# Scaling on GpSimd and a low-rank stage by pieces of tokens, at the opening of a recurrent layer

### Which function is being tuned?

```python
def rwkv7_mix(x, shift_prev, wkv0, mu, w_in, w0, w1, w2, a0, a1, a2, ...):
    x_prev = jnp.concatenate([shift_prev[:, None].astype(x.dtype), x[:, :-1]], axis=1)
    xx = x_prev - x
    xm = x[None] + xx[None] * mu[:, None, None, :]
    xr, xw, xk, xv, xa, xg = xm[0], xm[1], xm[2], xm[3], xm[4], xm[5]
    rkvg = jnp.einsum('jbtd,jde->jbte', jnp.stack([xr, xk, xv, xg]), w_in)
    w_log = -jax.nn.softplus(-(w0 + jnp.tanh(xw @ w1) @ w2)) - 0.5
    decay = jnp.exp(-jnp.exp(w_log.astype(F32)))
    a = jax.nn.sigmoid(a0 + (xa @ a1) @ a2)
    ...
```

### What does the change do?

GpSimd makes ten of the twelve scalings of n = 0 to 3 (all but the first two, which stay with ScalarE), each instruction awaited before the next; VectorE makes none of them. The second low-rank maps and the sigmoids of a piece of tokens follow its hidden rows at once, before the hidden rows of the next piece, in banks 4 to 7. The tanh becomes 2 sigmoid(2x) - 1, in two instructions. The r and k projections of items 0 and 1 wait for the last hidden rows' evictions instead of for sigmoids. The order of stores and loads of `ea` follows the new order.

```diff
         ps = [c.enter_context(nc.psum_tensor(f"ri_ps{i}", [P, AW], F32)) for i in range(NB)]
         ps_r, ps_k, ps_n, ps_M, ps_b = ps[0:2], ps[2:4], ps[4], ps[5], ps[6]
 
-        none = sb("none", [BLK, BLK])
+        none, minus = sb("none", [BLK, BLK]), sb("minus", [P, 1])
+        twice_d = sem("twice_d")
         zero_d, none_out = sem("zero_d"), sem("none_out")
         eye_in, first_in, first_d = sem("eye_in"), sem("first_in"), sem("first_d")
         c_in, sh_in, ws_in = sem("c_in"), sem("sh_in"), sem("ws_in")
...
         order = [(2 * k + i, q) for k in range(2) for q in range(3) for i in range(2)] + [(n, q) for n in (4, 5) for q in range(3)]
         mixed = {nq: 8 * (i + 1) for i, nq in enumerate(order)}
         SUB = 2 + 2 * (BLK - 1)
+        BY_ACT = 2
 
         def item(x):
             return x // 3, x % 3
+
+        def low_item(u):
+
+            return u % PAIRS, u // PAIRS
+
+        def low_rank(x):
+
+            ct, q = item(x)
+            return q * PAIRS + ct
 
         def corner_step(i):
 
...
             def load_ea(x):
                 ct, q = item(x)
                 lo, wd = PIECES[q]
-                sp.wait_ge(lo_out[x % 4], 16 * (x // 4 + 1))
+                sp.wait_ge(lo_out[low_rank(x) % 4], 16 * (low_rank(x) // 4 + 1))
                 sp.dma_start(ea[:, x % 3, :, 0:wd], g["ea"][:, ct * P:(ct + 1) * P, lo:lo + wd].rearrange("i p n -> p i n")).then_inc(ea_in[x % 3], 16)
 
             load_rk(0)
...
             sp.dma_start(g["p_shift"], g["x1"][T - 1:T]).then_inc(shift_out, 16)
             sp.dma_start(g["s_shift"], g["x1"][T:TA]).then_inc(shift_out, 16)
             for u in range(ITEMS):
-                ct, q = item(u)
+                ct, q = low_item(u)
                 lo, wd = PIECES[q]
                 sp.wait_ge(lo_ev, 2 * u + 2)
                 sp.dma_start(g["ea"][:, ct * P:(ct + 1) * P, lo:lo + wd].rearrange("i p n -> p i n"), lst[:, u % 4, :, 0:wd]).then_inc(lo_out[u % 4], 16)
-                if u in (2, 3, 4):
-                    load_ea(u - 2)
+                if u % PAIRS == 3:
+                    load_ea(q)
             for x in range(ITEMS + 3):
                 if 1 <= x and x + 2 < ITEMS:
 
...
             pe.wait_ge(turned_v, NT + 2)
             pe.wait_ge(turned_a, NT + 2)
             pe.wait_ge(ws_in, 64)
+            pe.wait_ge(c_in, 16 * NC)
             for q, (lo, wd) in enumerate(PIECES):
                 for j in range(2):
                     pe.wait_ge(xm_d, mixed[(j, q)])
...
                     for j in range(2):
                         last = nc.tensor.matmul(ps[q][half(j), 0:wd], w1[:, j, kd], xm[j][:, kd, lo:lo + wd], start=(kd == 0), stop=(kd == KD - 1))
                 last.then_inc(hid_mm, 1)
-            pe.wait_ge(hid_ev, 6)
-            pe.wait_ge(c_in, 16 * NC)
-            for u in range(ITEMS):
-                ct, q = item(u)
-                lo, wd = PIECES[q]
-                if u >= 4:
-                    pe.wait_ge(lo_ev, 2 * (u - 3))
-                for j in range(2):
-                    last = nc.tensor.matmul(ps[(2 * u + j) % NB][:, 0:wd], w2[half(j), ct * P:(ct + 1) * P], hid[half(j), lo:lo + wd], start=True, stop=True)
-                last.then_inc(lo_mm, 1)
+                pe.wait_ge(hid_ev, 2 * (q + 1))
+                for u in range(q * PAIRS, (q + 1) * PAIRS):
+                    ct = u % PAIRS
+                    if u >= 2:
+                        pe.wait_ge(lo_ev, 2 * (u - 1))
+                    for j in range(2):
+                        last = nc.tensor.matmul(ps[4 + (2 * u + j) % 4][:, 0:wd], w2[half(j), ct * P:(ct + 1) * P], hid[half(j), lo:lo + wd], start=True, stop=True)
+                    last.then_inc(lo_mm, 1)
 
             def project(out, i, x):
                 ct, q = item(x)
...
                     if x >= 2:
                         pe.wait_ge(r_ev, x - 1)
                     else:
-                        pe.wait_ge(lo_ev, 2 * (ITEMS - 3))
+                        pe.wait_ge(hid_ev, 6)
                     project(ps_r[x % 2], 0, x).then_inc(r_mm, 1)
                 if 0 <= y < ITEMS:
                     pe.wait_ge(sq_d, y + 1)
-                    pe.wait_ge(nrm_d, y) if y else pe.wait_ge(lo_ev, 2 * (ITEMS - 1))
+                    pe.wait_ge(nrm_d, y) if y else pe.wait_ge(lo_ev, 2 * ITEMS)
                     wd = PIECES[item(y)[1]][1]
                     nc.tensor.matmul(ps_n[:, 0:wd], same, sq[:, 0:wd], start=True, stop=True).then_inc(n_mm, 1)
                 if x == ITEMS:
...
                     if x >= 2:
                         pe.wait_ge(sq_d, x - 1)
                     else:
-                        pe.wait_ge(lo_ev, 2 * (ITEMS - 2))
+                        pe.wait_ge(hid_ev, 6)
                     project(ps_k[x % 2], 1, x).then_inc(k_mm, 1)
                 if z >= 0:
                     q = item(z)[1]
...
             for t in range(NT + 2):
                 act.wait_ge(tr, 2 * t + 2)
                 nc.scalar.copy(*turned_half(t, 1)).then_inc(turned_a, 1)
-            for n, q in order[0:6]:
+            for n, q in order[0:BY_ACT]:
                 scale(n, q)
             act.wait_ge(c_in, 16 * NC)
+            act.wait_ge(zero_d, 3)
             for q, (lo, wd) in enumerate(PIECES):
                 act.wait_ge(hid_mm, q + 1)
-                nc.scalar.activation(hid[half(0), lo:lo + wd], ps[q][half(0), 0:wd], ACT.Tanh).then_inc(hid_ev, 1)
+                nc.scalar.activation(hid[half(0), lo:lo + wd], ps[q][half(0), 0:wd], ACT.Sigmoid, scale=2.0).then_inc(twice_d, 1)
                 nc.scalar.activation(hid[half(1), lo:lo + wd], ps[q][half(1), 0:wd], ACT.Copy).then_inc(hid_ev, 1)
-            for u in range(ITEMS):
-                ct, q = item(u)
-                wd = PIECES[q][1]
-                act.wait_ge(lo_mm, u + 1)
-                if u >= 4:
-                    act.wait_ge(lo_out[u % 4], 16 * (u // 4))
-                for i in range(2):
-                    nc.scalar.activation(lst[:, u % 4, i, 0:wd], ps[(2 * u + i) % NB][:, 0:wd], ACT.Sigmoid, bias=cols[:, i, ct:ct + 1]).then_inc(lo_ev, 1)
+                act.wait_ge(twice_d, q + 1)
+                nc.scalar.activation(hid[half(0), lo:lo + wd], hid[half(0), lo:lo + wd], ACT.Identity, scale=2.0, bias=minus[half(0)]).then_inc(hid_ev, 1)
+                for u in range(q * PAIRS, (q + 1) * PAIRS):
+                    ct = u % PAIRS
+                    act.wait_ge(lo_mm, u + 1)
+                    if u >= 4:
+                        act.wait_ge(lo_out[u % 4], 16 * (u // 4))
+                    for i in range(2):
+                        nc.scalar.activation(lst[:, u % 4, i, 0:wd], ps[4 + (2 * u + i) % 4][:, 0:wd], ACT.Sigmoid, bias=cols[:, i, ct:ct + 1]).then_inc(lo_ev, 1)
 
             for x in range(ITEMS + 2):
                 ct, q = item(x)
...
 
             nc.gpsimd.memset(xT[:, :, 0:1], 0.0).then_inc(zero_d, 1)
             nc.gpsimd.memset(none[:], 0.0).then_inc(zero_d, 1)
+            nc.gpsimd.memset(minus[:], -1.0).then_inc(zero_d, 1)
+            pool.wait_ge(zero_d, 3)
+            pool.wait_ge(turned_v, NT + 2)
+            pool.wait_ge(turned_a, NT + 2)
+            pool.wait_ge(ready, 2)
+            for i, (n, q) in enumerate(order[BY_ACT:12]):
+                lo, m = PIECES[q][0], PROMPT[q]
+                if n >= 2:
+                    pool.wait_ge(hid_mm, q + 1)
+                for kd in range(KD):
+                    step(nc.gpsimd.tensor_scalar(xm[n % 2][:, kd, lo:lo + m], xT[:, kd, 1 + lo:1 + lo + m], omu[:, MIX[n], kd:kd + 1], None, ALU.mult), uv_d, 8 * i + kd + 1)
             for x in range(ITEMS + 1):
                 ct, q = item(x)
                 y, p = x - 1, x % 2
...
 
                 i = order.index((n, q))
                 lo, m = PIECES[q][0], PROMPT[q]
-                if n in (2, 3):
-                    dve.wait_ge(hid_mm, q + 1)
-                    for kd in range(KD):
-                        nc.vector.tensor_scalar(xm[n % 2][:, kd, lo:lo + m], xT[:, kd, 1 + lo:1 + lo + m], omu[:, MIX[n], kd:kd + 1], None, ALU.mult).then_inc(uv_d, 1)
-                    dve.wait_ge(uv_d, 8 * (i - 5))
+                if BY_ACT <= i < 12:
+                    dve.wait_ge(uv_d, 8 * (i - BY_ACT + 1))
                 else:
-                    dve.wait_ge(ua_d, 8 * (i + 1 if n < 2 else i - 5))
+                    dve.wait_ge(ua_d, 8 * (i + 1 if i < BY_ACT else i + 1 - 12 + BY_ACT))
                 for kd in range(KD):
                     nc.vector.scalar_tensor_tensor(xm[n % 2][:, kd, lo:lo + m], xT[:, kd, lo:lo + m], mu[:, MIX[n], kd:kd + 1],
                                                    xm[n % 2][:, kd, lo:lo + m], ALU.mult, ALU.add).then_inc(xm_d, 1)
...
             dve.wait_ge(turned_v, NT + 2)
             dve.wait_ge(turned_a, NT + 2)
             dve.wait_ge(mu_in, 16)
-            dve.wait_ge(zero_d, 2)
+            dve.wait_ge(zero_d, 3)
             step(nc.vector.tensor_tensor(dS[:], prv[:], xs[:], ALU.subtract), ready, 1)
```

### Where does the old version spend its time?

One profiled execution on the slowest core, in us unless ns is written; L12 is line 12 of the kernel. 1 busy time (PEld: TensorE's weight loads), 2 busy tenths in 40 slices (PEclk: granted clock), 3 DMA queues, 4 the chain that ended last, 5 costly groups with the idle time before them and its releaser, 6 DMA issues. The chain is left out here.

```text
span 1916.8 us, 30404 instructions
## 1 busy us (share of the span) xinstructions
PE 1712.7 (89%) x11692; PEld 977.6 (51%) x11692; DVE 1215.3 (63%) x2238; ACT 551.2 (29%) x1115; POOL 325.4 (17%) x340
## 2 busy tenths in 40 slices
PE   7999899999998998997689999998999767774977
PEld 4644554444445665443356666644445456662432
DVE  2025588898956666765887676659733346562388
ACT  0000472001114331111765555542222234341100
POOL 0101200000120001010013333310033203232120
PEclk9999999999998998998899999999999889897988
DMA  8425503230113315321654444552857576837402
GB/s 287 114 54 139 179 33 122 83 127 34 40 39 92 120 44 178 100 72 36 123 196 125 139 132 127 182 138 52 206 157 198 134 176 175 223 84 226 150 31 82
DMA packets 272767, 237.16 MB, mean 124 GB/s; under 512 B 131317, under 2 KB 228533, under 8 KB 272365
## 3 DMA queue, kind: packets, MB, share of 16 engines
q1 hardware_dynamic: 269364, 226.25, 40.7%
q0 software_dynamic: 3264, 9.02, 1.3%
HBM read 155.21 MB, written 84.53 MB: 125 GB/s over the span
## 5 line engine op out<-in xcount | busy, mean ns | idle before, releaser
L276 PE MATMUL ei_ps<-ev_w,ev_xT 128*128 128x512 f32 x384 | 167.9, 600 | 4.1 <-DMA ev_w<-in_e_w_in 4.1
L669 DVE TENSOR_SCALAR_CACHE_REDUCE ix_flags<-low,ix_cand 128x384 bf16<-128x384 f32 (+1 forms) x186 | 163.7, 942 | 12.2 <-DVE ix_cand L686 12.0
L586 PE MATMUL ix_ps<-ev_w,ev_xT 128*128 128x512 f32 x384 | 165.6, 593 | 0.0
L276 PEld LDWEIGHTS ei_ps<-ev_w,ev_xT 128*128 128x128 f32 x384 | 73.7, 193 | 96.3 <-issue 96.2
L2004 PE MATMUL ri_ps<-od_w,low 128*128 128x512 f32 x256 | 113.0, 601 | 7.3 <-ACT od_big L2208 6.4
L586 PEld LDWEIGHTS ix_ps<-ev_w,ev_xT 128*128 128x128 f32 x384 | 72.7, 190 | 91.0 <-issue 91.0
L1979 PE MATMUL ri_ps<-low,od_w 128*128 128x384 f32 (+1 forms) x384 | 116.8, 457 | 0.2 <-ACT od_big L2125 0.2
L1979 PE MATMUL ri_ps<-ri_xm,od_w 128*128 128x384 f32 (+1 forms) x384 | 115.0, 453 | 0.0
L2004 PE MATMUL ri_ps<-od_w,ri_xm 128*128 128x512 f32 x256 | 113.6, 598 | 0.0
L586 PE MATMUL ix_ps<-low,ev_xT 128*128 128x512 f32 x256 | 110.3, 592 | 0.0
L939 DVE CUSTOM_DVE_ANT_0 at_s<-at_pss,low 128x128 f32<-128x128 f32 (+7 forms) x64 | 48.4, 757 | 72.5 <-PE at_pss L831 71.2
(11 more groups left out here) (378 smaller groups left out, 3098.0 us busy)
## 6 DMA issues: line engine op xcount, KB each, us to landing
ev_w<-in_e_w_in SPq DMA_DIRECT2D x6, 2048.0 KB, 11.2
scratch_h<-ix_qiT SPq DMA_DIRECT2D x40, 256.0 KB
kz<-in_x_prompt SPq DMA_DIRECT2D x16, 512.0 KB, 5.8
od_w<-in_c_w_in SPq DMA_DIRECT2D x16, 512.0 KB
od_w<-in_c_w_in SPq DMA_DIRECT2D x4, 2048.0 KB, 8.7
scratch_h<-ei_stage POOLq DMA_DIRECT2D x24, 256.0 KB, 2.3
ev_w<-scratch_h SPq DMA_DIRECT2D x3, 2048.0 KB, 18.8
go_uvg<-scratch_h SPq DMA_DIRECT2D x8, 768.0 KB
```

Of the source, the lines that this page charges most:

```text
L276: last = nc.tensor.matmul(ps[n % NB][0:rows(t), 0:cw], xT[:, kd, t * P:t * P + rows(t)], rhs, start=(kd == 0), stop=(kd == KD - 1))
L586: last = nc.tensor.matmul(ps[n % NB][:], xT[:, kd, t * P:(t + 1) * P], w_rest[s][:, kd], start=(kd == 0), stop=(kd == KD - 1))
L669: link(nc.vector.tensor_scalar(flags[:, at:at + x.shape[1]], x, s, 0.0, op, ALU.add, accum_out=cnt[:, j:j + 1]), wait=j == NTOP - 1)
```

### How long did it take before?

| what | value |
|---|---|
| median of 3 runs | 1924.76 us (1923.0 to 1927.2) |
| the profiled execution's own time / its span | 1918.64 us / 1916.8 us |
| TensorE busy | 1712.7 us, 89% |
| VectorE busy | 1215.3 us, 63% |
| ScalarE busy | 551.2 us, 29% |
| GpSimd busy | 325.4 us, 17% |
| stage 950 to 978 us: TensorE / VectorE / ScalarE / GpSimd busy | 20.88 / 27.86 / 22.25 / 0.00 us of 28 |
| stage 1020 to 1245 us: the same | 225.00 / 157.25 / 118.95 / 78.12 us of 225 |
| GpSimd, two-input operation 128x384 (L2243) | 1.00 us mean |
| VectorE, addition L2302, 128x384 and 128x256 | 8 in 4.32 us and 8 in 3.25 us |

### Faster or slower?

New time over old: 1.0208, so slower.

The changed kernel takes 1966.49 us (median, 1963.38 to 1967.04) against 1925.98 us of the kernel before on the same chip: 40.5 us more, ratio 1.0208 with a 95% interval of 1.019 to 1.0227. The forecast was 1932 us, with a range of 1921 to 1944: the direction was right, the size was not.

What follows compares the result with a forecast made beforehand. VectorE's additions, held by GpSimd, were to bound the stage: 921.4 + 49.6 + 40 x 0.5 + 32 x 0.36 = 1002.5, TensorE's fifth block about 1006 instead of 999.1, 7 us lost: 1932 us, range 1921 to 1944.

Steps and rivals of the forecast that it cites:

- VectorE waiting for GpSimd at the shared memory: Low-rank stage: GpSimd's scalings exclude VectorE's additions, about 0.5 us each at 384 columns, 0.36 at 256; VectorE ends at 1002.5.
- 7 us lost: At TensorE's projections: the fifth block begins about 1006 instead of 999.1, and nothing behind it gives the time back.
- its price: A VectorE addition begun at 1046.38 beside a GpSimd operation took 1.23 us, ending 0.42 behind it: it waited.
- the estimate of 0.6 us for a scaling on GpSimd: GpSimd at 384 columns: half its two-input operation's slope (1.00 in the table) and a copy's 0.19 give 0.6 us.
- the forecast's sum: VectorE's end in the low-rank stage: 921.4 + 49.6 + 40 x 0.5 + 32 x 0.36 = 1002.5 instead of 985.5.
- TensorE's fifth projection block: It needs the first evicted projection, 3 us behind the scan's start: about 1006 instead of 977.8 + 21.3 = 999.1.
- the forecast's own scan: VectorE's scan behind the additions, which were to end at 1002.5 instead of 985.5.
- The rival: GpSimd's one-input scalings slip between VectorE's additions without holding them; 6 us won, 1918.5 us; faster had chance 0.15.

### Why the forecast had the direction and missed the size

The main cause: a scaling of 384 float32 columns (one input tensor, one factor per partition) takes GpSimd 1.31 us on average and never less than 1.24, where VectorE had made eight in 2.73 us. Ten groups, 80 instructions with a wait between them, make a chain of 103.0 us, from 918.39 to 1021.39, and VectorE's scan, which opens the pipeline of the layer, can't start before the last of them is scaled and added: it moved from 985.74 to 1025.39. With these scalings on GpSimd and nothing else changed the kernel took 1959.57 us against 1923.58; with everything else changed and the scalings left in place, 1926.47. So 36 of the 40.5 us come with the scalings' new place alone.

- **The forecast had VectorE waiting for GpSimd at the shared memory, 1002.5 us for the end of its additions, and 7 us lost.** The contention exists, but it didn't decide. Per group of eight at 384 columns VectorE's additions took 5.2 to 5.6 us instead of 4.32, 11.7 us more in all (59.3 instead of 47.6), where the forecast had 31.5; and VectorE then stood idle for 41.6 us in all, waiting for the next scaled group. With 84 of 96 additions left out GpSimd's chain still lasted 99.2 us instead of 103.0. The forecast took its price from a two-input operation of GpSimd, beside which a two-input product of VectorE (which it calls an addition) took 1.23 us; with a two-input product in place of each scaling the additions did grow by 33.5 us (81.1 instead of 47.6). The Trainium skill, GPSIMD Engine Reference, section Key points, says that GpSimd shares its interfaces to SBUF with VectorE and that there is contention with VectorE instructions that have two SBUF inputs. The lengthened additions, which have two, agree.
- **The step that failed was the estimate of 0.6 us for a scaling on GpSimd, half the slope of its two-input product and a small copy's 0.19 us.** At 384 columns it measured 1.31 us on average and 1.24 at the shortest, at 256 1.02 and 0.92. From the shortest of each width that is 2.5 ns per column and some 0.28 us beside it, where the forecast had some 1.05 ns and 0.19. One input isn't half of two. When the same factor was given as a second tensor, read again for every column, the operation got shorter: groups of eight took 7.5 to 8.7 us instead of 10.8 to 11.6, the chain 77.1 us, and the kernel 1942.80 us. The Trainium skill, GPSIMD Engine Reference, section Engine selection, calls operations with one input on GpSimd roughly line-rate. This trace disagrees, with at least 1.24 us on GpSimd against 0.34 us (2.73 for eight) on VectorE, and the measurement decides.
- **With the length right, the forecast's sum would have been bound by GpSimd, not by VectorE.** It added GpSimd's holds to VectorE's time and never compared the sum with the length of GpSimd's own chain of 80 operations. With the forecast's lengths and the 0.09 us between scalings that chain is an estimated 51 us and ends before VectorE; with the measured ones it was 103.0 us, from 918.39, and ended the stage.
- **The forecast let the late scan count from TensorE's fifth projection block on, which needs the first evicted projection.** In the order of TensorE's instructions the matmul of the first item's normalisation stands ahead of the fourth block and needs the square that ScalarE makes behind the scan. The square itself doesn't need the scan: it reads a projection that was done 36 us before it, and ScalarE's order of instructions holds it back; no run moved it. The slack was 3.7 us (square ready at 989.64, matmul at 993.33), not some ten. The 39.65 us of the scan less 3.7, and 2.2 us more for blocks that ran slowly after TensorE's idle time, are the 38.2 us by which the third item's block, the fifth, moved (999.14 to 1037.31). With the two-input product the same sum, 20.7 - 3.7 + 1.7, gives the 18.7 us by which it moved there. By this slack the forecast's own scan, some 17 us late, would have cost an estimated 13 us and not 7.
- **The rival, 6 us won by sigmoids that start early while the scalings hold nobody up, didn't show.** The scalings do lengthen the additions, and the early start wins nothing: with the new order alone the sigmoids began 7.7 us earlier and ended at the same time, since ScalarE waits 4.23 and 2.60 us for the hidden rows of the next piece; projections began at 979.53 instead of 977.78, and the kernel took 1926.47 us against 1923.58, a ratio of 1.0014 (0.9998 to 1.003).
- **Awaiting each scaling before the next costs something, for which the forecast had no term.** Without these waits the chain was 96.4 us instead of 103.0 and the kernel 1954.36 us in one execution.

What stays open: why GpSimd's scaling by a value is longer than its product of two tensors. A constant factor instead of one per partition took only 77 ns off. The remaining 2 of the 40.5 us also stay open. The two profiled executions differ by 48.1 us (spans of 1964.9 and 1916.8), 38.4 of them by the start of the recurrent stage behind (1556.7 and 1518.3) and most of the rest in that stage, which the change doesn't touch; from its first matmul to the first of the stage behind it, it took 234.5 us before, 243.2 after and up to 243.8 in the profiles of these kernels.

### What carries over to other kernels?

Before work is moved to a helper engine, write down the length of that engine's own chain, operations times the length of one measured operation of the same form, and compare it with the deadline; here 80 steps of 1.3 us, the wait between them included, stood against some 67 us (918.4 to 985.7). A length taken from another form of operation is not a bound: if no trace shows the form, allow for the longest operation seen on that engine at that size; the trace before had a GpSimd product of 384 columns at 1.31 us, the average that the scalings came to. When a stage comes late, find the first instruction in TensorE's order that needs it, since the slack ends there and not at the next large block.

### What did the runs show of the hardware?

- On GpSimd a product with a factor read again for each column as a second tensor was shorter (806 ns mean at 256 columns) than a scaling by a value per partition (924 ns at its shortest).
- After 23.55 us of idle time TensorE ran first at the lower of its two levels, 1.2 GHz: two matmuls took 1.65 us instead of 0.81. The granted clock was 0.50 of full speed while it waited (1025.0 to 1029.3 us), 0.74 from 1029.3 to 1037.3 and 1.00 from 1037 to 1045.
- VectorE's additions suffered more beside GpSimd's two-input products (7.2 to 8.9 us per group of eight at 384 columns, 4.32 alone) than beside its scalings (5.2 to 5.6 us), while GpSimd's own chain of scalings lost only 4 us to VectorE.
